# Two heads of the last group turned through DRAM, and k rotated before it is scaled

## What was changed

On VectorE k's rotation now waits for the sums of squares of k and no longer for the scaling; ScalarE's scaling of k waits for the rotation; the 32x32 transpose of k (`block_k`) comes behind the scaling. In groups 1 to 3 the rotation moves ahead of weight granule `w(4)`, in group 0 ahead of `w(5)`. In the last group, heads 0 and 1 of y1 are transposed in 32x32 blocks by VectorE (`first_turn`), stored to DRAM, fetched, and split into high and low parts; TensorE turns only heads 2 and 3. In the diff, the two first hunks (names of buffers and of a semaphore) are left out.

```diff
@@ -444,6 +446,11 @@
             fetch_p(last, 2)
             store_p(last, 3)
             fetch_p(last, 3)
+            sp.wait_ge(y1_blocked, GROUPS + 1)
+            sp.wait_ge(y1T_landed, MOVED * last)
+            store_blocks(between[2][:, 0:TT * 2 * P], first_blocks, y1_stored)
+            sp.wait_ge(y1_stored, 16 * GROUPS)
+            fetch_blocks(first_blocks, between[2][:, 0:TT * 2 * P], y1T_landed, n=P)
             for i, (h, t, c0, c1) in enumerate(OUT_PIECES):
                 sp.wait_ge(out_made, i + 1)
                 sp.dma_start(out[0, t * P:(t + 1) * P, h * COLS + c0:h * COLS + c1],
@@ -686,6 +693,7 @@
 
             def scale_k(g):
                 act.wait_ge(k_rstd_made, g + 1)
+                act.wait_ge(k_turned, g + 1)
                 for t in range(TT):
                     for h in range(HPG):
                         tile = k_s[:, t, h * HEAD_DIM:(h + 1) * HEAD_DIM]
@@ -715,8 +723,11 @@
                                    ACT.Copy).then_inc(y_hi, 1)
 
             def y1_hi_last():
-                for b in range(2):
-                    turned_hi(aT_hi, HPG * last + 2 * b, b, (y_turned, b + 1), y_hi)
+                act.wait_ge(y1T_landed, MOVED * GROUPS)
+                for t in range(TT):
+                    ins = act.activation(y_tiles(aT_hi, last, t)[:, 0:2], firstT[:, :, t].rearrange("p a h i -> p h a i"), ACT.Copy)
+                ins.then_inc(y_hi, 1)
+                turned_hi(aT_hi, HPG * last + 2, 1, (y_turned, 1), y_hi)
 
             def layer1(g, attend):
                 def w(j):
@@ -994,22 +1005,20 @@
             last = GROUPS - 1
             attend(last, 0)
 
-            def turn_y1_last(b):
-                pe.wait_ge(y1_made, HPG * last + 2 * b + 2)
-                pe.wait_ge(exp_made, HPG * last + 3 + b)
-                turn((0, 1), y1, y_turned, tiles=(2 * b, 2 * b + 1))
+            def turn_y1_last():
+                pe.wait_ge(y1_made, HPG * GROUPS)
+                pe.wait_ge(exp_made, HPG * GROUPS)
+                turn((0, 1), y1, y_turned, tiles=(2, 3))
 
             def y_needed(k):
                 if k % 2 == 0:
                     pe.wait_ge(y_split, 8 + (k // 2 + 1 if k >= HPG * last else 2 * (k // HPG) + 2))
 
             for j, (half, q) in enumerate(OUT1_ORDER):
-                inside = {6: lambda: turn_y1_last(1), 7: None}.get(j, lambda: attend(last, j + 1))
+                inside = {6: turn_y1_last, 7: None}.get(j, lambda: attend(last, j + 1))
                 granule(N_OUT1 + j, j % RING, half, ((qkv_out[2], TT * GROUPS), (gate_made, 2 * TT * GROUPS))[half],
                         aT_hi, aT_lo, GK * q, first=q == 0, last=q == 3, need=y_needed if j < 7 else None,
                         mid=inside, mid_at=0 if j == 6 else 3, closes=j == 5, last_of_all=j == 7)
-                if j == 4:
-                    turn_y1_last(0)
 
 
         @block.vector
@@ -1259,10 +1268,7 @@
 
             def rope(g, i, between=None):
 
-                if i == 0:
-                    dve.wait_ge(summed[0], g + 1)
-                else:
-                    dve.wait_ge(k_scaled, g + 1)
+                dve.wait_ge(summed[i], g + 1)
                 v4 = qk[i].rearrange("p t (h d) -> p t h d", h=HPG)
                 s4 = scratch[i].rearrange("p t (h d) -> p t h d", h=HPG)
                 for a, b in ((0, half), (half, 0)):
@@ -1276,8 +1282,16 @@
                     chain.done(ins)
                 tab = rope_tab[:, 2 * i, :, :].unsqueeze(2).to_broadcast([P, TT, HPG, HEAD_DIM])
                 chain.done(dve.tensor_tensor(v4, v4, tab, ALU.mult))
-                chain.done(dve.tensor_tensor(qk[i], qk[i], scratch[i], ALU.add))
+                ins = dve.tensor_tensor(qk[i], qk[i], scratch[i], ALU.add)
+                if i == 1:
+                    ins.then_inc(k_turned, 1)
+                    return
+                chain.done(ins)
                 blocks(scratch[i].rearrange("p t n -> p (t n)"), qk[i]).then_inc(qk_blocked[i], 1)
+
+            def block_k(g):
+                dve.wait_ge(k_scaled, g + 1)
+                blocks(scratch[1].rearrange("p t n -> p (t n)"), k_s).then_inc(qk_blocked[1], 1)
 
             def y1_turn(g):
                 dve.wait_ge(y1_made, HPG * (g + 1))
@@ -1312,8 +1326,9 @@
                     w(3)
                     rope(g, 0)
                     w(4)
+                    rope(g, 1)
                     w(5)
-                    rope(g, 1)
+                    block_k(g)
                     w(6)
                     w(7)
                     gate_z(g)
@@ -1351,6 +1367,20 @@
                 layer1(g, attend=True)
 
             last = GROUPS - 1
+            def first_turn():
+                dve.wait_ge(y1_made, HPG * last + 2)
+                dve.wait_ge(y_split, 8 + 2 * last)
+                for t in range(TT):
+                    dve.transpose(first_blocks.rearrange("p (b t h i) -> p t h b i", b=P // Q, t=TT, i=Q)[:, t],
+                                  y1[:, t, 0:2 * P].rearrange("p (h b i) -> p h b i", b=P // Q, i=Q)).then_inc(y1_blocked, 1)
+
+            def first_lo():
+                dve.wait_ge(y_hi, 8 + 2 * last + 1)
+                for t in range(TT):
+                    ins = dve.tensor_tensor(y_tiles(aT_lo, last, t)[:, 0:2], firstT[:, :, t].rearrange("p a h i -> p h a i"),
+                                            y_tiles(aT_hi, last, t)[:, 0:2].bitcast(F32), ALU.subtract)
+                ins.then_inc(y_split, 1)
+
             def w(j):
                 weight_lo(N_OUT1 + j, (N_OUT1 + j) % RING)
             head_max(last, 0)
@@ -1368,13 +1398,14 @@
             turn_probs(last, 3)
             y1_lo(last - 1)
             head_out(last, 1)
+            first_turn()
             w(6)
             w(7)
             head_out(last, 2)
-            y1_lo_bank(last, 0)
+            first_lo()
             head_out(last, 3)
             y1_lo_bank(last, 1)
-            dve.wait_ge(y_turned, 2)
+            dve.wait_ge(y_turned, 1)
             dve.wait_ge(w_used, N_OUT1 + 6)
             residual = xs[:, TT - 1, COLS:2 * COLS]
             chain.done(dve.tensor_tensor(residual, acc[1][TT - 1][:, :], residual, ALU.add))
```

More of the change, by code:

```diff
@@ L175, in bass_hybrid_trunk @@
         y1T = y1_blocks.rearrange("p (a t h i) -> p a t h i", a=P // Q, t=TT, h=HPG)
+        first_blocks = y1_blocks[:, 0:TT * 2 * P]
+        firstT = first_blocks.rearrange("p (a t h i) -> p a t h i", a=P // Q, t=TT, h=2)
         v_s = ysb[:, 1]
@@ L226, in bass_hybrid_trunk @@
         qk_scaled = sem("qk_scaled")
-        k_rstd_made, k_scaled = sem("k_rstd_made"), sem("k_scaled")
+        k_rstd_made, k_scaled, k_turned = sem("k_rstd_made"), sem("k_scaled"), sem("k_turned")
         qk_blocked = [sem("q_blocked"), sem("k_blocked")]
```

## What the kernel has to compute

```python
def moba_layer(x, norm_g, w_in, q_norm, k_norm, w_out):
    B, S, _ = x.shape
    h = rms_norm(x, norm_g)
    q, k, v, z = jnp.split(h @ w_in, 4, axis=-1)
    ...
    q = rope(rms_norm(heads(q), q_norm))
    k = rope(rms_norm(heads(k), k_norm))
    v = heads(v)
    o = moba_attention(q, k, v).transpose(0, 2, 1, 3).reshape(B, S, D_INNER)
    return x + (o * jax.nn.silu(z)) @ w_out
```

## Baseline

| What | Value |
|---|---|
| Median of 3 runs | 408.77 us (408.57 to 409.35) |
| Profiled execution, its own time | 409.49 us |
| Its span | 407.3 us |
| TensorE (PE) busy | 403.0 us, 99% |
| VectorE (DVE) busy | 313.0 us, 77% |
| ScalarE (ACT) busy | 237.7 us, 58% |
| GpSimd (POOL) busy | 41.3 us, 10% |
| Granted TensorE clock | 90% of full speed or more in all 40 slices |
| Chain that ended last | PE 99% |

### Profiler output for the unedited kernel

How to read it: one execution, slowest core, us unless ns; L and a number is a source line. 1 busy time by engine, 2 the same in 40 slices (tenths; PEclk the granted TensorE clock), 3 DMA queues, 4 the chain that set the end, 5 groups by cost and what they waited for, 6 DMA issues and landing times.

```text
span 407.3 us, 5585 instructions
## 1 busy us (share of the span) xinstructions
PE 403.0 (99%) x2038; PEld 343.7 (84%) x2038; DVE 313.0 (77%) x424; ACT 237.7 (58%) x429; POOL 41.3 (10%) x46
## 2 busy tenths in 40 slices
PE   8999999999999999999999999999999999999997
PEld 8989889899888888888878888888888888888886
DVE  4888997998988945865866989669896698987522
ACT  5863653453643635548757695586965778846410
POOL 1177000000000000602200210010100201000000
PEclk9999999999999999999999999999999999999999
DMA  8997669677386965495869689996999969759202
GB/s 265 385 371 224 227 207 326 209 251 266 138 289 224 379 210 205 152 371 201 202 203 377 198 248 300 304 280 180 291 293 309 281 210 301 231 199 296 51 2 103
DMA packets 61930, 99.37 MB, mean 244 GB/s; under 512 B 12368, under 2 KB 23760, under 8 KB 61904
## 3 DMA queue, kind: packets, MB, share of 16 engines
q1 hardware_dynamic: 61184, 97.96, 74.3%
q10 hardware_dynamic: 720, 1.07, 0.8%
HBM read 85.90 MB, written 13.11 MB: 243 GB/s over the span
## 4 chain that ended last, share of the span: by engine, by line
PE 99%; issue 0%; DVE 0%
PE acc L823 24%; PE acc L825 24%; PE acc L824 24%; PE acc L859 3%; PE acc L881 3%; PE acc L880 3%; PE acc L878 3%; PE aux L823 3%; PE aux L824 3%; PE aux L825 3%; PE aux L957 2%; PE acc L900 1%; PE aux L956 1%; PE aux L966 1%; PE aux L968 1%; PE aux L967 1%
## 5 line engine op out<-in xcount | busy, mean ns | idle before, releaser
L1023 DVE TENSOR_TENSOR w_lo<-raw,w_hi 128x2048 fp32r<-128x2048 f32 x65 | 148.2, 2285 | 21.0 <-ACT w_hi L530 20.8
L530 ACT ACTIVATE w_hi<-raw 128x2048 fp32r<-128x2048 f32 x64 | 121.7, 1909 | 38.7 <-PE acc L825 13.1
L823 PE MATMUL acc<-w_hi,hT_hi 128*128 128x512 f32 x304 | 121.5, 400 | 0.0
L825 PE MATMUL acc<-w_hi,hT_lo 128*128 128x512 f32 x304 | 118.6, 390 | 0.0
L824 PE MATMUL acc<-w_lo,hT_hi 128*128 128x512 f32 x304 | 118.3, 389 | 0.0
L825 PEld LDWEIGHTS acc<-w_hi,hT_lo 128*128 128x128 f32 x304 | 57.1, 188 | 12.3
L824 PEld LDWEIGHTS acc<-w_lo,hT_hi 128*128 128x128 f32 x304 | 57.2, 188 | 11.5
L823 PEld LDWEIGHTS acc<-w_hi,hT_hi 128*128 128x128 f32 x304 | 57.1, 188 | 11.3
L823 PE MATMUL acc<-w_hi,aT_hi 128*128 128x512 f32 x124 | 49.6, 400 | 0.0
L825 PE MATMUL acc<-w_hi,aT_lo 128*128 128x512 f32 x124 | 48.4, 390 | 0.0
L824 PE MATMUL acc<-w_lo,aT_hi 128*128 128x512 f32 x124 | 48.3, 390 | 0.0
(11 more groups left out here) (149 smaller groups left out, 546.7 us busy)
## 6 DMA issues: line engine op xcount, KB each, us to landing
raw<-in_w_in_dram SPq DMA_DIRECT2D x46, 1024.0 KB, 8.0
raw<-in_w_out_dram SPq DMA_DIRECT2D x16, 1024.0 KB, 6.6
raw<-in_w_pool_dram SPq DMA_DIRECT2D x4, 1024.0 KB, 6.7
wide<-between SPq DMA_DIRECT2D x32, 128.0 KB, 5.3
between<-wide SPq DMA_DIRECT2D x8, 512.0 KB, 3.2
qkT<-between SPq DMA_DIRECT2D x24, 128.0 KB, 3.1
p_between<-p_blocks SPq DMA_DIRECT2D x16, 192.0 KB, 3.5
p_blocks<-p_between SPq DMA_DIRECT2D x64, 48.0 KB, 2.4
```

Source lines behind the costliest of these rows:

```text
L530: act.activation(w_hi[:, slot, :], raw[:, slot, :], ACT.Copy).then_inc(hi_made, 1)
L823: pe.matmul(a, shi, whi, start=first and k == 0, stop=False)
L825: ins = pe.matmul(a, slo, whi, start=False, stop=(last or closes and t == TT - 1) and k == GK - 1)
L1023: dve.tensor_tensor(w_lo[:, slot, :], raw[:, slot, :], w_hi[:, slot, :].bitcast(F32), ALU.subtract).then_inc(w_split, 1)
```

## Forecast, written ahead of the run

TensorE, busy for 99% of the span, was taken to bound the kernel. 408.8 + 3 x 2.2 - 0.4 - 0.6 = 414.4 us; predicted 414.3 us, range 412.4 to 415.6.

## Measured

Slower: a run takes 1.8% more time than it did.

The changed kernel took 416.83 us (median of 5, 414.77 to 417.18) against 408.77 us before (408.57 to 409.35): a ratio of 1.018, with a 95% interval of 1.0164 to 1.0195. The profiled execution took 416.83 us, with a span of 414.6 us, against 407.3 us. TensorE is busy for about the same time (404.9 us, 403.0 before); what the span gained is mostly idle time of TensorE.

What follows compares the result with a forecast made beforehand.

Steps and rivals of the forecast that it cites:

- The main cause: Groups 1 to 3: third head's probabilities queue behind k's scaling, now waiting for its rotation; TensorE stops 2.2 us each.
- The size of a stop: Third head's values product, groups 1 to 3: it starts near 344.1, not 341.90, a stop of 2.2 us.
- the price of a stop: Groups 1 to 3: TensorE, without slack, doesn't win back the 2.2 us idle each time; 3 x 2.2 us added.
- The two gains: Last group's y1 transposes and layer 1's first scores: 0.4 us and 0.6 us come off TensorE's time.
- Taking one turn off TensorE: y1's last group: four transposes leave TensorE, 0.60 us from first start to last end, 0.4 us counted as gain.
- The way through DRAM: y1's last group: store and fetch have two granules' time until the tiles are needed and stay hidden.
- The stop at the first scores: Layer 1, first group: k's blocks are ready over 1 us earlier, so TensorE's wait goes, a gain of 0.6 us.

## Looking back

### Why the prediction was right in its direction and mechanism, and too low in its time

**The main cause, forecast and shown.** The kernel became 8.1 us slower (416.83 against 408.77) through three new stops of TensorE, worth 6.3 us, and through a fall of its clock behind the first of them, worth 1.6 us. The forecast was 414.3 us, from three such stops and two small gains. In each of groups 1 to 3 TensorE waits 1.94 to 1.96 us for the probabilities of head 2, which ScalarE lays out behind the scaling of k, which now waits for the rotation of k, which stands on VectorE behind the output of head 1. With the probabilities laid out ahead of the scaling, and nothing else changed, the stops were gone and the kernel took 409.57 us instead of 416.83. With the rotation moved ahead of the output of head 1 instead, two of the three stops shrank from 1.94 to 0.56 us and the third from 1.96 to 1.35 us, and the time to 410.96 us. The Trainium skill says on "TensorE: Matmul & The Clock Gate" (section "Architectural detail: the array is 16× 32×32, not 1× 128×128") that the queues of ScalarE and VectorE are strictly first in, first out; the trace agrees, as ScalarE stood idle for 3.27 us with the probabilities behind the waiting scaling.

**The size of a stop: right.** Three times 2.2 us was forecast, by adding up the output of head 1, the rotation, the scaling and the probabilities as the trace before has them: 6.6 us. The distances between the values products grew by 2.12, 2.10 and 2.10 us: 6.3 us. The change of k alone, with its gain at the first scores, cost 6.0 us over the kernel run beside it (415.08 against 409.10).

**The step that failed: the price of a stop.** The forecast took a stop as idle time and no more: a fall of the clock had no term in its sum. In the profiled execution the granted clock fell to 0.50, the lower of its two levels (1.2 and not 2.4 GHz), after the stop in group 1, and this cost 1.64 us. Four of the changed kernel's five executions (416.81 to 417.18 us) had a mean clock of 0.995 or 0.996; the fifth had 0.999 and took 414.77 us, which lies by the forecast 414.3 us. The range of 412.4 to 415.6 us had no room for it. 416.83 less 1.64 is 415.2 us. The other 0.9 us over the forecast is of the size of the spread: the profiled execution before took 409.49 us, 0.7 us over the median of 408.77 from which the sum started, and the profiled one after began its first products 0.6 us later than that one.

**Why the clock fell there, and not elsewhere: only partly known.** Of eight stops of 1.94 or 1.96 us in three profiles, two were followed by a low clock: the first of three here, the first of two in a kernel that kept the old order of k in group 1, and none of three in a kernel with the change of k alone. So it isn't tied to one place in the program. The mean clock of each execution says the same: it was 0.995 or 0.996 in four of five executions of the changed kernel, in two of four with the old order of k in group 1, in none of four with the change of k alone, and in one of ten with the rotation moved ahead and so with shorter stops. In 68 executions without these stops (38 of the kernel before and 10 each with the probabilities ahead of the scaling, with the turn through DRAM alone, and with k's old order in groups 1 to 3) it was 0.999 or 1.000, so the fall comes with the stops. Whether the turn through DRAM makes it more likely (four of five against none of four) is open. The Trainium skill says on the same page (section "What's actually happening") that the chip watches TensorE's activity on a count that runs freely and doesn't begin anew with the kernel, so that the point of a transition varies. By that rule the same stop can be followed by a low clock in one execution and not in another. The runs agree in that, with executions of one kernel at 412.47 us (mean clock 1.000) and 414.83 us (0.995), but the rule itself wasn't tried.

**The two gains: there in the trace, and smaller in the time than forecast.** Taking one turn off TensorE was forecast at 0.4 us, and the trace shows 0.45 us, after as well as with this part alone (408.92 us, ratio 0.9994, within the spread). The way through DRAM was forecast to stay hidden, and TensorE has no wait for it in either trace. The stop at the first scores was forecast to go, for 0.6 us, as the blocks of k are ready over 1 us earlier. They are: against TensorE's products they were stored 1.56 us earlier, and the stop was gone in the profiled execution (0.73 us there). But this isn't sure. The wait came back with 0.72 us in the kernel with the rotation ahead of head 1's output, which has the same order in group 0: there the blocks of k were fetched 4.7 us after their store (202.48 to 207.15), after the change 3.3 us (202.95 to 206.27). And with k's order as before and only the turn moved to DRAM, 0.46 of the 0.73 us were gone as well. So the gain doesn't hang on VectorE's order alone; that it hangs on the DMA traffic is inferred from the times of the fetches and wasn't tried. With both gains and without the loss the kernel took 409.27 us, 0.44 us less than before, where 1.15 us were expected (ratio 0.9984, 0.9966 to 1.0002).

**What adds up.** In the profiles before and after: 6.32 us of stops, 1.64 us of clock, about 0.2 us of slower starts behind the other two stops, less 0.73 us at the first scores and 0.45 us of the turn, plus the 0.49 us by which that execution was already later at the first scores: 7.5 us, and the spans differ by 7.3 us.

### What to carry to other kernels

A wait moved to another engine's result also holds up all that stands behind it in its own queue: look not only at whether the waiting instruction has slack, but at the first instruction behind it that TensorE needs (here 1.3 us of slack against 3.3 us of new wait), and either put that one ahead or leave the wait out. Price a stop of a saturated TensorE a little over its length (2.10 us for a stop of 1.94 us here), and give the range room for a fall of the clock behind it, here 1.6 us for a stop of 1.94 us in some executions. A gain of half a microsecond in a kernel whose executions spread by 2 us is to be read from the trace.

### What the runs showed of the hardware that wasn't expected

- Behind 2 of 8 stops of 1.94 or 1.96 us in the profiles the granted clock of TensorE fell to 0.50. It fell after the stop, with TensorE busy again (0.6 us after it in one trace, within 0.2 us in the other), stayed low for about 3.4 us and took 1.64 and 1.62 us. Six stops of the same length, and the shorter ones of 0.56 to 1.35 us in another profile, left no mark; but one execution of the kernel with these shorter stops, without a profile, also had a mean clock of 0.996.
- The same swap of ScalarE's order that removed three stops of TensorE made a new one of 0.85 us two granules later, at the first scores of the last group. The time from the store of k's blocks to their fetch ran from 3.2 to 6.7 us over all groups and profiles. In group 0 it was 3.3 us in three profiles and 4.4 to 4.7 us in three others, though all six have the same order of work up to there. Why isn't known.
